# Gate and up panels of a SwiGLU layer: the high weights times high and low rows in one matmul of 512 columns

## The chip, the cores and the metric

The kernel runs on the 8 cores of one Trainium2 chip. In the FFN each core does 256 of the 2048 rows, with no exchange between cores. The time is that of the slowest core, in microseconds (us) on the device. A core has TensorE (PE in the profile; PEld is its weight loads), VectorE (DVE), ScalarE (ACT), GpSimd (POOL) and SyncE (SP), which issues most DMAs.

## The reference

A decoder layer: pooling and mLSTM mixing, cross-attention into 256 memory tokens, and a dense SwiGLU FFN, each between two RMS norms on a residual stream, in float32. The change touches the first half of the last part:

```python
def swiglu(xn, wg, wu, wd):
    return (jax.nn.silu(xn @ wg) * (xn @ wu)) @ wd
# D_MODEL = 1024, D_FF = 2816, 2048 rows
h = rmsnorm(x, g_ffn_pre[l])
x = x + rmsnorm(swiglu(h, w_gate[l], w_up[l], w_down[l]), g_ffn_post[l])
```

## The kernel before

**Split operands.** Each float32 operand of a large matmul is held as a high half, rounded to the type FR (`fp32r` in the profile), and a low half, the rest. `three` (L414 to L418) forms a product from them by three matmuls into one PSUM region: high weights times high rows (L416), high weights times low rows (L417), low weights times high rows (L418). The three lines load their weights each for itself.

**The stream of weights.** All weights come in units of 128x1024 through a list, `STREAM`. SyncE moves unit n into one of 4 raw buffers once VectorE is done with unit n - 4. ScalarE rounds it to the high half in a slot (L915), VectorE subtracts to get the low half (L1252). The FFN's units use 8 slots in a ring, 4 in `v_slots` and 4 in `w_slots`. On both engines `post(p)` does all units up to p that are not yet done, at its place in the engine's own order; VectorE waits there for ScalarE's half of each unit, and ScalarE for the raw buffer's DMA and the slot.

**The FFN.** D_FF is cut into 22 blocks of 128, index j. For each j TensorE multiplies a gate panel and an up panel (8 blocks k of 128 rows each, `three` for every k) into two PSUM banks, 128 x 256: features by the core's 256 tokens. Then, for j > 0, it does the down step of block j - 1: 2 token tiles times 2 halves of 512 columns, one `three` each (the last four blocks put off the second tile until the end). The down step waits for `act_ready`, the next gate panels for `hidden_ready`. The stream's order is gate 0, up 0, gate 1, up 1, down 0, gate 2, up 2, down 1, and so on.

The rows' own scale of the RMS norm is applied after the product. VectorE's loop over j, in its order: wait for the gate panel; product of PSUM and the broadcast scale into `silu` (L1730); `post` to gate + 6, two units in most turns; wait for the up panel; product into `hidden` (L1735); product of `hidden` and `silu` (L1737), once ScalarE has applied SiLU; low half of the activation (L1739), once ScalarE has rounded the high half; `post` to up + 6, one unit in most turns. ScalarE's loop, in its order: SiLU (L1223), `post`, rounding of the activation (L1229), `post`. `own.after(ins)` makes VectorE wait for its own instruction before the next one. The normed rows, both halves, are in `turned`, which holds [low, k, token], so that high and low rows of one k lie 2048 elements apart.

Of the kernel before, what the change touches and what calls it, by code (L numbers as in the profile page):

```python
# [14 lines left out]
ALU = mybir.AluOpType  # L15
# [4 lines left out]
P = 128  # L20
SEQ = 2048
D = 1024
KT = D // P
OWN = SEQ // CORES
# [62 lines left out]
def slot_of(n):  # L87
    name, j = STREAM[n]
    if n >= POST_AT:
        return POST_SLOTS[(n - POST_AT) % len(POST_SLOTS)]  # L90
    return {"x": X_SLOT + j % 8, "w_v": V_SLOT + j, "w_k": K_SLOT + j, "mem": MEM_SLOT + j}[name]


def post_slot(p):
    return slot_of(POST_AT + p)
# [37 lines left out]
def program(nc, t):  # L133
    with ExitStack() as es:
# [9 lines left out]
        def two_lives(name, slots):  # L144

            with nc.sbuf_tensor(f"{name}_slots", [P, slots, 2, UNIT], FR) as first:
                pass
            return first, sb(name, [P, slots * 2 * UNIT])

        spare_slots, spare = two_lives("spare", LATE_SLOT - SPARE_SLOT)  # L150
        late_slots, late = two_lives("late", SLOTS - LATE_SLOT)

        def slot(s, low):

            if s < V_SLOT:
                return w_slots[:, s, low]
            if s < X_SLOT:
                return v_slots[:, s - V_SLOT, low]
            if s < SPARE_SLOT:
                return x_slots[:, s - X_SLOT, low]  # L160
            return spare_slots[:, s - SPARE_SLOT, low] if s < LATE_SLOT else late_slots[:, s - LATE_SLOT, low]

        with nc.sbuf_tensor("turned", [P, 2, KT, OWN], FR) as turned:
# [60 lines left out]
        rx_rows = u[:, HALO:HALO + OWN]  # L224
        pair2 = lambda ap: ap.rearrange("p (e n) -> p e n", e=2)
        silu, hidden = pair2(late[:, 4096:4096 + 2 * OWN]), pair2(late[:, 4608:4608 + 2 * OWN])
        act_hi, act_lo = (late_slots[:, 0, low, 0:ACT_BUFS * OWN].rearrange("p (e n) -> p e n", e=ACT_BUFS)
                          for low in range(2))
        x_own = values_row[:, 0:TT * D].rearrange("p (i n) -> p i n", i=TT)
# [6 lines left out]
        ps = es.enter_context(nc.psum_tensor("ps", [P, 8, BANK], F32))  # L236
# [8 lines left out]
        v_done, k_done, k_turned, state_done, ss_done, rs_spread, rows_turned, cols_done, used = (  # L245
            sem(n) for n in ("v_done", "k_done", "k_turned", "state_done", "ss_done", "rs_spread", "rows_turned",
                             "cols_done", "used"))
# [23 lines left out]
        first_lo, q_out, rx_ready, gate_ready = (sem(n) for n in ("first_lo", "q_out", "rx_ready", "gate_ready"))  # L271
# [137 lines left out]
        def _(pe):  # L409
# [4 lines left out]
            def three(out, w, x, start, stop):  # L414

                nc.tensor.matmul(out, w[0], x[0], start=start, stop=False)  # L416
                nc.tensor.matmul(out, w[0], x[1], start=False, stop=False)  # L417
                return nc.tensor.matmul(out, w[1], x[0], start=False, stop=stop)  # L418
# [21 lines left out]
            def panel_w(s, k):  # L440
                return [slot(s, low)[:, k * P:(k + 1) * P] for low in range(2)]
# [240 lines left out]
            for h in range(HEADS):  # L682
                nc.tensor.matmul(ps[:, h, 0:OWN], k_t[:, h, own0:own0 + P], q_t[:, h], start=True, stop=True)
                nc.tensor.matmul(ps[:, h, OWN:PAIR], k_t[:, h, own0 + P:BLK], q_t[:, h, P:],
                                 start=True, stop=True).then_inc(s_done, 1)
# [21 lines left out]
            def share(s, i, half, k):  # L707

                p = (OUT_U, WO_U)[s] + k
                ready(POST_AT + p)  # L710
                w = [slot(post_slot(p), low)[:, half_of(half)] for low in range(2)]
                return three(ps[:, Y_BANK[s][i] + half], [turned[:, low, k, token(i)] for low in range(2)], w,
                             k == 0, k == KT - 1)
# [36 lines left out]
            for k in range(4, KT):  # L750
                for half in range(2):
                    ins = share(0, 0, half, k)
# [3 lines left out]
            for k in range(4, KT):  # L756
                ins = share(0, 1, 0, k)
# [11 lines left out]
            for q in range(HEADS):  # L769
# [3 lines left out]
                for e in range(2):  # L773
                    p = WQ_U + 2 * q + e
                    ready(POST_AT + p)
                    for k in range(KT):
                        if q == 0 and e == 0 and k % 4 == 0:

                            pe.wait_ge(h_lo, 3 + k // 4)
                        ins = three(ps[:, WQ_BANK[q], e * OWN:(e + 1) * OWN], panel_w(post_slot(p), k),  # L780
                                    [turned[:, low, k] for low in range(2)], k == 0, k == KT - 1)
# [3 lines left out]
            for heads_now in (range(HEADS - 1), (HEADS - 1,)):  # L785
                for i in range(TT):
                    for h in heads_now:
                        pe.wait_ge(query_lo, h + 1)
                        pe.wait_ge(key_lo, h + 1)
                        for e in range(2):  # L790
                            j = 2 * h + e
                            ins = three(two_banks(XS_BANK[i])[:, h * N_MEM:(h + 1) * N_MEM],
                                        [q[:, token(i)] for q in panel_of(x_q, j)], panel_of(mem_k, j), e == 0, e == 1)
# [3 lines left out]
            def memory_values(k, m, half):  # L797
                p = MV_U + k
                ready(POST_AT + p)
                at = slice((k % 4) * N_MEM + m * P, (k % 4) * N_MEM + (m + 1) * P)  # L800
                return three(ps[:, MV_BANK[m] + half], [slot(MEM_SLOT + k // 4, low)[:, at] for low in range(2)],
                             [slot(post_slot(p), low)[:, half_of(half)] for low in range(2)], k == 0, k == KT - 1)

            for k in range(KT - 2):
                for m in range(2):
                    for half in range(2):
                        ins = memory_values(k, m, half)
                ins.then_inc(used, 1)
                if k >= 4:
# [3 lines left out]
                    for c in range(KT):  # L813
                        ins = nc.tensor.transpose(tile_bank(P_BANK[i])[:, c], x_probs[i][:, c * P:(c + 1) * P], ident[:])
                    ins.then_inc(p_turned, 1)
            for half in range(2):
                for m in range(2):
                    for k in (KT - 2, KT - 1):
                        ins = memory_values(k, m, half)
# [5 lines left out]
            for q in range(HEADS):  # L825

                pe.wait_ge(mv_lo, (2, 3, 4, 4)[q])
                for j in (2 * q, 2 * q + 1):
                    for m in range(2):
                        ins = three(ps[:, 2 + q, (j % 2) * OWN:(j % 2 + 1) * OWN],  # L830
                                    [mem_v(m, low)[:, j * P:(j + 1) * P] for low in range(2)],
                                    panel_of(x_q, 2 * q + m), m == 0, m == 1)
                ins.then_inc(pv_done, 1)
            for k in range(KT):
                pe.wait_ge(o_lo, k // 2 + 1)
                for half in range(2):
                    ins = share(1, 0, half, k)
                    if k == KT - 1:
                        ins.then_inc(y_done, 1)
            for k in range(KT):  # L840
                ins = share(1, 1, 0, k)
# [5 lines left out]
            for _ in range(4):  # L847
                nc.tensor.matmul(ps[:, H_BANK[1][1]], ident[:], state[:].rearrange("p h e -> p (h e)")[:, 0:BANK],  # L848
                                 start=True, stop=True)
# [15 lines left out]
            for j in range(FF):  # L865
                if j >= 2:
                    pe.wait_ge(hidden_ready, j - 1)
                for e, name in enumerate(("w_gate", "w_up")):
                    p = FF_AT[name, j]
                    ready(POST_AT + p)  # L870
                    for k in range(KT):
                        if p == FF_U and k % 4 == 0:
                            pe.wait_ge(h_lo, 7 + k // 4)
                        if p == FF_U + 1 and k == 4:
                            spread_rx(1)
                        ins = three(ps[:, 2 + 2 * (j % 2) + e, 0:OWN], panel_w(post_slot(p), k),
                                    [turned[:, low, k] for low in range(2)], k == 0, k == KT - 1)
                    ins.then_inc(used, 1)
                if 0 < j <= LATE:
                    for i in range(TT):  # L880
                        for half in range(2):
                            ins = down(j - 1, i, half)
                    ins.then_inc(used, 1)
                elif LATE < j < FF - 1:

                    down(j - 1, 0, 0)
                    down(j - 1, 0, 1).then_inc(used, 1)
# [6 lines left out]
            for half in range(2):  # L894
                for j in range(LATE + 1, FF):
                    ins = down(j, 1, half)
# [340 lines left out]
        def _(dve):  # L1237
            own = Own(dve, dve_own)
# [329 lines left out]
            for i in range(TT):  # L1568
                by = heads_pair(h_rs[:, i]).unsqueeze(3).to_broadcast([P, 2, 2, DH])
                ins = nc.vector.tensor_tensor(heads[:, i].rearrange("p (b h) e -> p b h e", b=2),  # L1570
                                              by_pair(N_BANK[i])[:, :, :, 0:DH], by, ALU.mult)
# [128 lines left out]
            for i in range(TT):  # L1700
                post(45 if i else 43)
                dve.wait_ge(p_hi, i + 1)
                for half in range(2):
                    hi, lo = (x_q(half, low)[:, :, token(i)] for low in range(2))
                    ins = nc.vector.tensor_tensor(lo, tile_bank(P_BANK[i])[:, 4 * half:4 * half + 4], hi.bitcast(F32),
                                                  ALU.subtract)
# [18 lines left out]
            for j in range(FF):  # L1725
                e, gate, up = j % 2, FF_AT["w_gate", j], FF_AT["w_up", j]
                dve.wait_ge(used, gate + 1)
                if j >= 2:
                    dve.wait_ge(hidden_ready, j - 1)
                nc.vector.tensor_tensor(silu[:, e], ps[:, 2 + 2 * e, 0:OWN], rx_rows, ALU.mult).then_inc(gate_ready, 1)  # L1730
                post(min(gate + (6 if j else 4), POST_UNITS - 1))
                dve.wait_ge(used, up + 1)
                if j >= 2:
                    dve.wait_ge(act_ready, j - 1)
                own.after(nc.vector.tensor_tensor(hidden[:, e], ps[:, 3 + 2 * e, 0:OWN], rx_rows, ALU.mult))  # L1735
                dve.wait_ge(silu_ready, j + 1)
                nc.vector.tensor_tensor(hidden[:, e], hidden[:, e], silu[:, e], ALU.mult).then_inc(hidden_ready, 1)  # L1737
                dve.wait_ge(act_hi_ready, j + 1)
                nc.vector.tensor_tensor(act_lo[:, j % ACT_BUFS], hidden[:, e], act_hi[:, j % ACT_BUFS].bitcast(F32),  # L1739
                                        ALU.subtract).then_inc(act_ready, 1)  # L1740
                post(min(up + (6 if j else 5), POST_UNITS - 1))
# [62 lines left out]
```

## Time and profile before

| | us |
|---|---|
| median of 3 runs (lowest, highest) | 606.78 (604.51, 607.44) |
| the profiled execution | 606.65 |
| its span on the slowest core (core 2) | 604.8 |
| spans of the eight cores | 600.3 to 604.8 |
| TensorE busy | 586.3 |
| VectorE busy | 422.6 |
| ScalarE busy | 297.4 |
| granted TensorE clock, mean | 0.998 of 2.4 GHz |

The profile is of one execution on the slowest core. A matmul's record runs from its start to its modelled end, and the next one starts while it is still open, so busy times of TensorE and the mean ns of a matmul are not its price: the distance between starts is. In a row of the timeline, [0.48 <-ACT ...] is how long the engine sat idle ahead of it and who ended that.

### The profile page before, as it was taken

The numbers are of one execution on the slowest core, as the hardware profiler recorded it, in microseconds if no ns is written. First come the engines' busy times: TensorE is split into PE (matmuls) and PEld (weight loads), VectorE is DVE, ScalarE is ACT, GpSimd is POOL, SyncE is SP. The second block draws the span as 40 slices with busy tenths as digits, with TensorE's granted clock in tenths as the row PEclk, the third lists the DMA queues.
The fourth block names the chain that finished last, engine by engine and source line by source line (L and its number), as shares of the span: only waits on it lengthen the run. The fifth ranks groups of instructions, "written<-read, shape, count | busy, mean of one in ns | idle before, by whom it ended". The sixth has DMA issues, their size and how long they took to land.

```text
span 604.8 us, 9882 instructions; the slowest of 8 cores (600.3 to 604.8 us)
## 1 busy us (share of the span) xinstructions
PE 586.3 (97%) x3924; PEld 536.6 (89%) x3924; DVE 422.6 (70%) x711; ACT 297.4 (49%) x502; POOL 8.1 (1%) x24
## 2 busy tenths in 40 slices
PE   3999999999999999999999999999999999999995
PEld 3899998899899888979889988878999999999994
DVE  2839967926763599988799786778666556665665
ACT  4729552355253344447465564557444444434343
POOL 1000000000000001000000000000000000000000
PEclk9999999999999999999999999999999999999999
DMA  7732120012012103529646634623666565556411
GB/s 206 229 126 89 55 103 36 2 56 83 1 36 70 36 35 122 173 77 280 235 164 215 215 127 155 190 90 135 212 212 198 184 190 194 175 186 197 175 70 69
DMA packets 24588, 81.71 MB, mean 135 GB/s; under 512 B 2720, under 2 KB 4768, under 8 KB 24544
## 3 DMA queue, kind: packets, MB, share of 16 engines
q1 hardware_dynamic: 23136, 76.59, 38.6%
q0 software_dynamic: 1264, 4.46, 2.3%
q8 instruction: 31, 0.51, 0.3%
q14 instruction: 13, 0.11, 0.1%
q10 hardware_dynamic: 144, 0.05, 0.0%
HBM read 80.04 MB, written 1.05 MB: 134 GB/s over the span
## 4 chain that ended last, share of the span: by engine, by line
PE 90%; DVE 6%; DMA 2%; ACT 1%; issue 1%; SPq 0%; DVEq 0%; ACTq 0%
PE ps L416 23%; PE ps L418 22%; PE ps L417 22%; PE ps L427 8%; PE ps L428 7%; PE ps L502 2%; DMA raw<-in_w_k 2%; DVE conv L1376 1%; PE ps L488 1%; PE ps L525 1%; DVE v_slots L1252 1%; DVE w_slots L1252 1%; PE ps L848 1%; PE ps L513 1%; PE ps L729 1%
## 5 line engine op out<-in xcount | busy, mean ns | idle before, releaser
L1252 DVE TENSOR_TENSOR w_slots<-raw,w_slots 128x1024 fp32r<-128x1024 f32 x58 | 69.5, 1221 | 25.7 <-ACT w_slots L915 25.5
L1252 DVE TENSOR_TENSOR v_slots<-raw,v_slots 128x1024 fp32r<-128x1024 f32 (+1 forms) x59 | 70.7, 1223 | 23.6 <-ACT v_slots L915 23.4
L915 ACT ACTIVATE w_slots<-raw 128x1024 fp32r<-128x1024 f32 x58 | 59.2, 1047 | 6.0 <-DMA raw<-in_wq 3.0
L416 PE MATMUL ps<-turned,w_slots 128*128 128x256 f32 x216 | 61.2, 283 | 0.9 <-DVE turned L1631 0.9
L915 ACT ACTIVATE v_slots<-raw 128x1024 fp32r<-128x1024 f32 (+1 forms) x59 | 60.2, 1051 | 2.6 <-DMA raw<-in_w_v 1.4
L418 PE MATMUL ps<-turned,w_slots 128*128 128x256 f32 x216 | 61.1, 283 | 0.0
L417 PE MATMUL ps<-turned,w_slots 128*128 128x256 f32 x216 | 61.1, 283 | 0.0
L417 PE MATMUL ps<-turned,v_slots 128*128 128x256 f32 x200 | 56.0, 280 | 0.0
L418 PE MATMUL ps<-turned,v_slots 128*128 128x256 f32 x200 | 56.0, 280 | 0.0
L416 PE MATMUL ps<-turned,v_slots 128*128 128x256 f32 x200 | 55.9, 280 | 0.0
L427 PE MATMUL ps<-v_slots,late_slots 128*128 128x264 f32 x192 | 47.0, 287 | 0.0
L428 PE MATMUL ps<-v_slots,late_slots 128*128 128x256 f32 x192 | 46.5, 281 | 0.0
L416 PEld LDWEIGHTS ps<-turned,w_slots 128*128 128x128 f32 x216 | 41.4, 192 | 1.6 <-issue 1.1
L417 PEld LDWEIGHTS ps<-turned,w_slots 128*128 128x128 f32 x216 | 41.4, 192 | 0.4
L418 PEld LDWEIGHTS ps<-turned,w_slots 128*128 128x128 f32 x216 | 41.4, 192 | 0.0
L417 PEld LDWEIGHTS ps<-turned,v_slots 128*128 128x128 f32 x200 | 37.6, 188 | 0.4
L416 PEld LDWEIGHTS ps<-turned,v_slots 128*128 128x128 f32 x200 | 37.6, 188 | 0.4
L418 PEld LDWEIGHTS ps<-turned,v_slots 128*128 128x128 f32 x200 | 37.9, 190 | 0.0
L1376 DVE SCALAR_TENSOR_TENSOR conv<-u,columns,conv 128x512 f32<-128x512 f32 x48 | 36.1, 752 | 1.7
L427 PEld LDWEIGHTS ps<-v_slots,late_slots 128*128 128x128 f32 x192 | 36.2, 188 | 0.3 <-issue 0.3
L428 PEld LDWEIGHTS ps<-v_slots,late_slots 128*128 128x128 f32 x192 | 36.2, 188 | 0.0
L416 PE MATMUL ps<-late_slots,w_slots 128*128 128x512 f32 (+1 forms) x96 | 35.4, 369 | 0.0
(326 smaller groups left out, 1535.4 us busy)
## 6 DMA issues: line engine op xcount, KB each, us to landing
raw<-in_w_gate SPq DMA_DIRECT2D x22, 512.0 KB, 3.2
raw<-in_w_up SPq DMA_DIRECT2D x22, 512.0 KB, 4.5
raw<-in_w_down SPq DMA_DIRECT2D x22, 512.0 KB, 4.0
raw<-in_x SPq DMA_DIRECT2D x15, 512.0 KB, 3.9
raw<-in_wk SPq DMA_DIRECT2D x8, 512.0 KB, 3.6
raw<-in_w_out SPq DMA_DIRECT2D x8, 512.0 KB, 5.5
raw<-in_wq SPq DMA_DIRECT2D x8, 512.0 KB, 4.2
raw<-in_wv SPq DMA_DIRECT2D x8, 512.0 KB, 4.2
```

The lines of the kernel that those rows point to most:

```text
L416: nc.tensor.matmul(out, w[0], x[0], start=start, stop=False)
L417: nc.tensor.matmul(out, w[0], x[1], start=False, stop=False)
L418: return nc.tensor.matmul(out, w[1], x[0], start=False, stop=stop)
L427: nc.tensor.matmul(ps[:, bank, 0:VA], x[xl], w[wl][:, 0:VA], start=begin, stop=end)
L428: ins = nc.tensor.matmul(ps[:, bank + 1, 0:VW - VA], x[xl], w[wl][:, VA:VW], start=begin, stop=end)
L488: ins = nc.tensor.transpose(ps[:, bank, h * P:(h + 1) * P], k_t[:, h, i * P:(i + 1) * P], ident[:])
L502: ins = nc.tensor.matmul(out, kn[:, i % 2, h], vn[:, v_slot(n), h], start=i == 0 and h % 2 == 0, stop=i == tiles - 1 and h % 2 == 1)
L513: ins = nc.tensor.matmul(ps[:, ss_bank(n), i:i + 1], square_space[:, 0, i * P:(i + 1) * P], ones[:], start=True, stop=True)
L525: ins = nc.tensor.matmul(ps[:, M1, i * P:(i + 1) * P], col.to_broadcast([P, P]), ident[:], start=True, stop=True)
L915: ins = nc.scalar.activation(hi, data, ACT.Copy)
L1252: ins = nc.vector.tensor_tensor(lo, data, hi.bitcast(F32), ALU.subtract)
L1376: ins = nc.vector.scalar_tensor_tensor(to, tap(c), taps[:, panel, c:c + 1], to, ALU.mult, ALU.add)
```

## The change

The two banks of a j are now filled in full, 2 x 256 columns. Per k one matmul of 512 columns multiplies the high weights with the high and the low rows, the first into columns 0 to 255, the second into 256 to 511; a second one, of 256 columns, adds low weights times high rows to the first half. In the last k the order of the two is turned round. VectorE multiplies both halves by the broadcast scale in one instruction of 512 columns into a buffer `sums_of`, and adds the halves in another, of 256, both for gate and for up. The down steps, ScalarE, the stream, and every other part are as before.

```diff
+        sums_of = [pair2(late[:, 5120 + 512 * n:5632 + 512 * n]) for n in range(2)]
+        rx_both = rx_rows.unsqueeze(1).to_broadcast([P, 2, OWN])
...
-                    for k in range(KT):
+                    bank, last = 2 + 2 * (j % 2) + e, KT - 1
+                    both = lambda k, stop: nc.tensor.matmul(pair2(ps[:, bank]), panel_w(post_slot(p), k)[0], turned[:, :, k],
+                                                            start=k == 0, stop=stop)
+                    low = lambda k: nc.tensor.matmul(ps[:, bank, 0:OWN], panel_w(post_slot(p), k)[1], turned[:, 0, k],
+                                                     start=False, stop=False)
+                    for k in range(last):
...
-                        ins = three(ps[:, 2 + 2 * (j % 2) + e, 0:OWN], panel_w(post_slot(p), k),
-                                    [turned[:, low, k] for low in range(2)], k == 0, k == KT - 1)
-                    ins.then_inc(used, 1)
+                        both(k, False)
+                        low(k)
+                    low(last)
+                    both(last, True).then_inc(used, 1)
...
-                nc.vector.tensor_tensor(silu[:, e], ps[:, 2 + 2 * e, 0:OWN], rx_rows, ALU.mult).then_inc(gate_ready, 1)
+                own.after(nc.vector.tensor_tensor(sums_of[0], pair2(ps[:, 2 + 2 * e]), rx_both, ALU.mult))
+                nc.vector.tensor_tensor(silu[:, e], sums_of[0][:, 0], sums_of[0][:, 1], ALU.add).then_inc(gate_ready, 1)
...
-                own.after(nc.vector.tensor_tensor(hidden[:, e], ps[:, 3 + 2 * e, 0:OWN], rx_rows, ALU.mult))
+                own.after(nc.vector.tensor_tensor(sums_of[1], pair2(ps[:, 3 + 2 * e]), rx_both, ALU.mult))
+                own.after(nc.vector.tensor_tensor(hidden[:, e], sums_of[1][:, 0], sums_of[1][:, 1], ALU.add))
```

## Rows read from the trace of the kernel before

**Rows 1.** The page: busy us of each engine; shares of the chain that ended last.

```profile
PE 586.3 (97%) x3924; PEld 536.6 (89%) x3924; DVE 422.6 (70%) x711; ACT 297.4 (49%) x502; POOL 8.1 (1%) x24
...
PE 90%; DVE 6%; DMA 2%; ACT 1%; issue 1%; SPq 0%; DVEq 0%; ACTq 0%
```

**Rows 2.** Windows: stretch, its length, busy us per engine, clock, DMA share, GB/s.

```profile
409.00:417.00 8.00, 6.65 (x53) 6.08 (x52) 7.71 (x17) 6.86 (x14) 0.53 (x1) 1.00 0.20 63
...
427.00:470.00 43.00, 43.00 (x309) 40.49 (x308) 28.95 (x41) 20.40 (x28) 0.00 (x0) 1.00 0.65 209
```

**Rows 3.** Groups of TensorE, 411 to 590.2 us: count | busy, mean ns | idle before.

```profile
L416 PE MATMUL ps<-turned,w_slots 128*128 128x256 f32 x184 | 52.2, 283 | 0.9 <-DVE turned L1631 0.9
...
L416 PE MATMUL ps<-turned,v_slots 128*128 128x256 f32 x168 | 47.0, 280 | 0.0
```

**Rows 4.** TensorE in order of time: start, duration, what; first matmul of each kind.

```profile
452.06 0.28 PE L416 MATMUL ps<-turned,v_slots 128*128 128x256 f32 x1
...
457.66 0.40 PE L416 MATMUL ps<-w_slots,late_slots 128*128 128x512 f32 x1
...
460.39 0.28 PE L416 MATMUL ps<-turned,w_slots 128*128 128x256 f32 x1
...
466.14 0.40 PE L416 MATMUL ps<-w_slots,late_slots 128*128 128x512 f32 x1
...
491.46 0.40 PE L416 MATMUL ps<-v_slots,late_slots 128*128 128x512 f32 x1
...
494.25 0.28 PE L416 MATMUL ps<-turned,v_slots 128*128 128x256 f32 x1
```

**Rows 5.** VectorE in order of time, its first turns over j.

```profile
417.24 0.42 DVE L1730 TENSOR_TENSOR late<-ps,u 128x256 f32<-128x256 f32 x1
...
424.83 0.42 DVE L1730 TENSOR_TENSOR late<-ps,u 128x256 f32<-128x256 f32 x1
426.68 1.23 DVE L1252 TENSOR_TENSOR v_slots<-raw,v_slots 128x1024 fp32r<-128x1024 f32 x1 [1.43 <-ACT v_slots L915]
...
428.96 0.42 DVE L1735 TENSOR_TENSOR late<-ps,u 128x256 f32<-128x256 f32 x1
429.41 0.43 DVE L1737 TENSOR_TENSOR late<-late 128x256 f32<-128x256 f32 x1
430.32 0.43 DVE L1739 TENSOR_TENSOR late_slots<-late,late_slots 128x256 fp32r<-128x256 f32 x1 [0.48 <-ACT late_slots L1229]
431.27 1.22 DVE L1252 TENSOR_TENSOR w_slots<-raw,w_slots 128x1024 fp32r<-128x1024 f32 x1 [0.52 <-ACT w_slots L915]
432.41 0.42 DVE L1730 TENSOR_TENSOR late<-ps,u 128x256 f32<-128x256 f32 x1
```

**Rows 6.** ScalarE in order of time, in the same turn.

```profile
425.28 0.42 ACT L1223 ACTIVATE late<-late 128x256 f32<-128x256 f32 x1 [1.82 <-DVE late L1730]
425.60 1.04 ACT L915 ACTIVATE v_slots<-raw 128x1024 fp32r<-128x1024 f32 x1
```

**Rows 7.** Groups of VectorE, 419 to 587 us: the gate product.

```profile
L1730 DVE TENSOR_TENSOR late<-ps,u 128x256 f32<-128x256 f32 x20 | 8.5, 423 | 10.8 <-PE ps L418 10.8
```

**Rows 8.** The tile ps on VectorE (ns min/median/max, starts); a waited 512-column product and its successor.

```profile
L1680 DVE TENSOR_TENSOR vn<-ps,u x4: 683/684/685, 339.6 to 348.2; 128x512 f32<-128x512 f32 x4
...
595.56 0.69 DVE L1603 TENSOR_TENSOR late<-ps,k_t 128x512 f32<-128x512 f32 x1 [0.26 <-ACT late L1120]
596.29 0.15 DVE L127 TENSOR_SCALAR row_stat<-row_stat 128x1 f32<-128x1 f32 x1
```

**Rows 9.** TensorE in order of time: the first matmul of the down step of j = 1.

```profile
432.31 0.39 PE L416 MATMUL ps<-v_slots,late_slots 128*128 128x512 f32 x1
```

**Rows 10.** VectorE and TensorE in order of time at the FFN's end.

```profile
581.04 0.42 DVE L1730 TENSOR_TENSOR late<-ps,u 128x256 f32<-128x256 f32 x1
...
591.78 0.43 DVE L1739 TENSOR_TENSOR late_slots<-late,late_slots 128x256 fp32r<-128x256 f32 x1 [0.48 <-ACT late_slots L1229]
...
592.94 0.39 PE L416 MATMUL ps<-w_slots,late_slots 128*128 128x512 f32 x1
```

## The prediction

> **What bounds the kernel now.** I read the page's busy shares and its chain first. TensorE is busy 97% of the span and holds 90% of the chain that ended last, VectorE 6% [rows 1]. Matmuls overlap in these records, so busy is not enough; two stretches cut by the windows view say the same of the stage that the change touches: from 427 to 470 us TensorE has no gap, VectorE works 28.95 of 43.00 us (67%) and ScalarE 20.40 [rows 2]. The changed matmuls are 184 + 168 = 352 per line of `three`, with panels in two buffers [rows 3], one for each of the 22 x 2 x 8 row blocks.
>
> Next I took TensorE's pace from the starts of its matmuls. 48 matmuls of 256 columns from v_slots take 457.66 - 452.06 = 5.60 us, 116.7 ns each; 48 from w_slots 466.14 - 460.39 = 5.75 us, 119.8 ns each. Twelve of 512 columns take 460.39 - 457.66 = 2.73 us (227.5 ns each), another twelve 494.25 - 491.46 = 2.79 us (232.5 ns) [rows 4]. The 283 ns of the groups is a latency, not a price.
>
> The last view is VectorE in order of time, over one turn of its loop over j. The first turns here show it with no wait for TensorE: product of gate at 424.83, the two splits at 426.68 and (back to back) after it, product of up at 428.96, the hidden product, the low half of the activations at 430.32, one split at 431.27, next product of gate at 432.41 [rows 5]. One turn is 432.41 - 424.83 = 7.58 us, and the turn before is 424.83 - 417.24 = 7.59. In it VectorE sits still twice for 1.43 and 0.48 us and once for 0.52, always for ScalarE. These pauses are not slack: ScalarE applies SiLU at 425.28, as soon as VectorE's product is there, and only behind it, in its own order, rounds the next unit, at 425.60 [rows 6]. If VectorE's product comes later, ScalarE's rounding and with it the split come later by as much. So the turn is a rigid loop through two engines, though each looks half idle.
>
> TensorE's own turn is 24 x 2 matmuls of 256 columns and 12 of 512: (5.60 or 5.75) + (2.73 or 2.79) = 8.33 to 8.54, about 8.45 us. The spare per turn is 8.45 - 7.58 = 0.87 us. The groups confirm it: over 20 turns VectorE waited for TensorE ahead of the gate product 10.8 us in all, 0.54 a turn, the first turns (where VectorE is behind) counted with the rest [rows 7].
>
> **TensorE's part of the change.** Per k, 3 x 256 columns become 512 + 256. Nothing of the columns goes, only one weight load of three. For a w_slots panel: 3 x 119.8 = 359.4 ns before; after, 230 (the middle of 227.5 and 232.5; the moving rows lie in two runs of 256, which no row shows) + 119.8 = 349.8, so 9.6 less. For v_slots: 3 x 116.7 = 350.1 against 230 + 116.7 = 346.7, so 3.4 less. Sum: 184 x 9.6 + 168 x 3.4 = 1.8 + 0.6 = 2.3 us off TensorE. With 512 columns at 232.5 it is 1.5 us; were they as dear per column as the w_slots ones (239.6) it is -1.0. Both ends are small beside what follows, and a gain here can't show if TensorE waits.
>
> The rows say that 512 columns cost twice 256 nearly exactly. The Trainium skill ("TensorE: Matmul & The Clock Gate", Back-to-back issue gap) gives N/2.4 + 2.5 ns, that is 109.2 and 215.8 ns, 2.5 ns less for a merged pair; by it TensorE would gain 352 x 2.5 = 0.9 us. Same sign, and no different end.
>
> **VectorE's part.** In place of one product of 128x256 from PSUM, each of gate and up now has a product of 128x512 with the broadcast row and a sum of 128x256. The same product exists in the query step: 684 ns [rows 8]. It is waited for (own.after), and behind a waited 512-column product the next instruction starts 596.29 - 595.56 = 0.73 us later [rows 8]. A 256-column instruction in SBUF that something waits for passes on in 0.45 us (the hidden product, ready for ScalarE from 429.41 on, 0.45 after the product of up [rows 5]), and the old product passed on in 0.45 too (424.83 to 425.28 [rows 5, 6]). So each panel adds 0.73 + 0.45 - 0.45 = 0.73 us, and a turn 1.46. Bounds for one panel: 0.69 if the waits cost nothing, 0.85 if the product from PSUM beside a busier bank takes a tenth of a microsecond more than its row.
>
> Is it on VectorE's loop? Gate: product, sum, SiLU, rounding, split: yes, all of it lies ahead of the pause for ScalarE. Up: product, sum, hidden product, rounding of the high half, low half: yes. New turn: 7.58 + 1.46 = 9.04 us, against 8.3 to 8.45 for TensorE. The cover of 0.87 us is gone by 0.6 to 0.7 us a turn, so the order of the two turns round: VectorE sets the pace.
>
> **What is late next.** TensorE's down step of unit j-1 waits for the low half of the activations (act_ready). The first turns have little in store: the low half of j = 1 ends at about 430.32 + 0.43 = 430.75, two turns' extra is 2.92, so 433.67; its down step began at 432.31 [rows 9]. TensorE waits from j = 1 on, about 0.6 us in every turn. Behind the waiting matmul stand the next gate and up panels, but VectorE has those long in store, so this does not feed back: the loop is paced by VectorE alone. DMA follows VectorE's splits and has four raw buffers; a slower split only gives each transfer more time.
>
> **The end, counted along VectorE.** Gate product of j = 20: 417.24 + 20 x (7.585 + 1.46) = 417.24 + 180.9 = 598.1 (before: 581.04 [rows 10]). Its up product comes 4.13 us later before (428.96 - 424.83 [rows 5]) and 4.86 after: 603.0. From up's product to the end of the low half: 430.32 + 0.43 - 428.96 = 1.79, after 2.52: 605.5. For j = 21 no unit is left to split; gate product and sum take 1.16 (0.73 + 0.43): up's product at 606.7, low half done at 609.2. TensorE's last down step, which began at 592.94 [rows 10] with the low half ready at 591.78 + 0.43 = 592.2 [rows 10], begins at about 609.3. All behind it is unchanged: span 604.8 + (609.3 - 592.94) = 604.8 + 16.3 = 621.1 us. The profiled execution took 606.65 us, 1.85 outside the span; 622.9 then. It lies 0.13 below the median of 606.78, so the sum stands for the median too: **623 us**, 2.7% slower.
>
> **The rivals.**
> A. VectorE hides it, TensorE stays the bound: 606.8 - 2.3 = 604.5 us. For it: VectorE's work rises only from 67% by 1.46 / 8.45 = 17 points to 84% of TensorE's 100%. Against it: the pauses for ScalarE are of one length in every turn (1.43, 0.48, 0.52), slack would vary. It decides at 0.87 us added per turn: it needs 0.6 us of those pauses to be absorbed. 6%. The Trainium skill ("Perfetto Trace Analysis", Identifying the Most-Contended Engine) has the engine with the highest occupancy as the one to optimize; read as a forecast it gives this rival, and what VectorE's pauses show is against it.
> B. No change within 0.5%: pauses absorbed in part, so that a turn takes 8.5 to 8.6 us, 606.8 +- 3. It needs an added 0.9 to 1.0 per turn where I count 1.46. 4%.
> C. Clock: with a pause in each turn TensorE is granted 1.2 GHz in places. Its turn would be near 16.7 us, 7.7 more than VectorE's 9.04; three such turns make 646 us. Against it: from 409 to 417 TensorE worked 6.65 of 8.00 us at a granted 1.00 (2.4 GHz) [rows 2], a larger pause share than 0.6 in 9.04. 3%.
> D. The moving rows in two runs stream slower. It decides only above (9.04 - 8.35) / 16 = 43 ns a pair, a fifth of its price; below that it vanishes in TensorE's waiting. 2%, about 626 us.
> The forecast has 85%. Its own range: 0.69 to 0.85 per panel moves 2 x 21 panels by -1.7 to +5 us: 621 to 628; if turn and tail hold more slack than the first turns show, 3 us less.
>
> **Numbers.** Changes under 0.5% (3 us) can't be told from none here. The likeliest case gives the time, 623. The range 618 to 628 holds the forecast nearly whole; A, B and most of C stay outside. Slower by over 0.5%: 85 + 3 + 2 = 90, and 1 of B's edge, so 91%; same 3%; faster 6%.
>
> **What would show it.** Right: VectorE's turn near 9.04 us with the same pauses of 1.43, 0.48 and 0.52; its idle ahead of the gate product gone; a wait of TensorE of about 0.6 us for the low half (act_ready) in the down steps from j = 1 on; the last down step near 609; product 684 ns, sum 425 ns. TensorE's pair of 512 + 256 near 347 to 350 ns. Wrong: TensorE without gaps after 430 us, or ScalarE's rounding starting before SiLU, or pauses shorter than 1.43 us.

## The result, and the profile after

The changed kernel takes 622.67 us (median of 4 runs, 621.4 to 623.93), the kernel before 605.85 in the same comparison (604.51 to 607.44). The ratio is 1.0277, 95% interval 1.0240 to 1.0313: slower, by 16.8 us. 623 us were forecast. The profiled execution took 621.4 us. Some executions ran with the cores of a die at a lower clock, and a kernel's time below is the median of the others; the kernel with VectorE's side alone had only one of those and the one with an idle sum two, so these two have no interval.

The page of the kernel after, for the rows of [rows 1]: busy us of each engine with its share of the span, then the shares of the chain that ended last.

```profile
PE 588.6 (95%) x3572; PEld 518.5 (84%) x3572; DVE 451.7 (73%) x755; ACT 297.9 (48%) x502; POOL 8.1 (1%) x24
...
PE 66%; DVE 22%; ACT 7%; issue 3%; DMA 2%; DVEq 0%; SPq 0%; ACTq 0%
```

352 matmuls are gone (3924 to 3572), and VectorE works 29 us more. The page's shares still make TensorE the busiest engine by far. What has moved is the chain: TensorE from 90 to 66%, VectorE from 6 to 22%, ScalarE from 1 to 7%. The FFN's loop through the two small engines is now on it.

Windows of the kernel after (stretch, length, busy us of PE, PEld, DVE, ACT, POOL, clock, DMA share, GB/s), for [rows 2]:

```profile
427.00:470.00 43.00, 39.70 (x203) 32.84 (x202) 31.72 (x45) 16.59 (x23) 0.00 (x0) 1.00 0.59 182
602.00:608.00 6.00, 4.87 (x15) 3.88 (x15) 3.40 (x8) 2.53 (x4) 0.00 (x0) 0.72 0.00 0
```

Before, TensorE had no gap from 427 to 470; now it lacks 3.30 us in 43.00. The first wait, of 1.63 us, is in this stretch, and the idle time counts only from the end of a matmul's record, so 3.30 us is not the price of a turn; that is worked out from starts, further below. VectorE went from 67 to 74% and nothing of the page would call it the bound. VectorE in order of time, kernel after, for [rows 5]:

```profile
414.97 0.69 DVE L1738 TENSOR_TENSOR late<-ps,u 128x512 f32<-128x512 f32 x1
...
424.00 0.69 DVE L1738 TENSOR_TENSOR late<-ps,u 128x512 f32<-128x512 f32 x1
424.72 0.43 DVE L1739 TENSOR_TENSOR late<-late 128x256 f32<-128x256 f32 x1
426.58 1.23 DVE L1260 TENSOR_TENSOR v_slots<-raw,v_slots 128x1024 fp32r<-128x1024 f32 x1 [1.43 <-ACT v_slots L923]
427.72 1.22 DVE L1260 TENSOR_TENSOR w_slots<-raw,w_slots 128x1024 fp32r<-128x1024 f32 x1
428.86 0.68 DVE L1744 TENSOR_TENSOR late<-ps,u 128x512 f32<-128x512 f32 x1
429.58 0.43 DVE L1745 TENSOR_TENSOR late<-late 128x256 f32<-128x256 f32 x1
430.04 0.42 DVE L1747 TENSOR_TENSOR late<-late 128x256 f32<-128x256 f32 x1
430.94 0.43 DVE L1749 TENSOR_TENSOR late_slots<-late,late_slots 128x256 fp32r<-128x256 f32 x1 [0.48 <-ACT late_slots L1237]
431.89 1.22 DVE L1260 TENSOR_TENSOR w_slots<-raw,w_slots 128x1024 fp32r<-128x1024 f32 x1 [0.52 <-ACT w_slots L923]
433.04 0.68 DVE L1738 TENSOR_TENSOR late<-ps,u 128x512 f32<-128x512 f32 x1
...
595.62 0.68 DVE L1738 TENSOR_TENSOR late<-ps,u 128x512 f32<-128x512 f32 x1
...
602.56 0.43 DVE L1749 TENSOR_TENSOR late_slots<-late,late_slots 128x256 fp32r<-128x256 f32 x1 [0.48 <-ACT late_slots L1237]
602.90 0.68 DVE L1738 TENSOR_TENSOR late<-ps,u 128x512 f32<-128x512 f32 x1
...
603.96 0.68 DVE L1744 TENSOR_TENSOR late<-ps,u 128x512 f32<-128x512 f32 x1
...
606.04 0.43 DVE L1749 TENSOR_TENSOR late_slots<-late,late_slots 128x256 fp32r<-128x256 f32 x1 [0.48 <-ACT late_slots L1237]
```

One turn is 433.04 - 424.00 = 9.04 us (7.58 before). Product to sum is 0.72, sum to next 0.46, and the three pauses for ScalarE have the lengths they had: 1.43, 0.48, 0.52. No row here waits for TensorE. Who waited for whom on TensorE, 411 to 612 us, kernel after (us in total, times, longest):

```profile
PE ps L418 <- DVE late_slots L1749: 12.3, 20, 1.8
```

L418 is the first matmul of a `three`, here of the down step, L1749 the low half of the activation: 20 waits. The sum of 12.3 us, too, is less than the delay in the starts. TensorE in order of time, kernel after, at the first wait and at the last down steps (for [rows 9, 10]):

```profile
429.50 0.39 PE L874 MATMUL ps<-turned,v_slots 128*128 128x512 f32 x1
431.52 0.47 PE L418 MATMUL ps<-v_slots,late_slots 128*128 128x512 f32 x1 [1.63 <-DVE late_slots L1749]
...
603.13 0.47 PE L418 MATMUL ps<-w_slots,late_slots 128*128 128x512 f32 x1 [1.84 <-DVE late_slots L1749]
...
604.12 0.43 PE L419 MATMUL ps<-w_slots,late_slots 128*128 128x512 f32 x1
604.35 0.63 PE L420 MATMUL ps<-w_slots,late_slots 128*128 128x512 f32 x1
604.78 0.63 PE L418 MATMUL ps<-w_slots,late_slots 128*128 128x512 f32 x1
...
607.34 0.59 PE L418 MATMUL ps<-w_slots,late_slots 128*128 128x512 f32 x1
607.76 0.39 PE L419 MATMUL ps<-w_slots,late_slots 128*128 128x512 f32 x1
```

The down step of j = 1 could start 0.23 us behind the 512-column matmul at 429.50 and starts at 431.52. The last one, of j = 21, starts at 607.34. For the comparison of spans, the first matmul of the FFN, in the kernel before and in the kernel after:

```profile
411.12 0.36 PE L416 MATMUL ps<-turned,w_slots 128*128 128x256 f32 x1 [0.94 <-DVE turned L1631]
```

```profile
408.84 0.47 PE L874 MATMUL ps<-turned,w_slots 128*128 128x512 f32 x1 [0.94 <-DVE turned L1639]
```

### The profile page after: what moved, and what is told of

Same layout as the page of the kernel before. It is cut to its first block, busy times and chain, and to the rows that moved or that the text cites. A ratio compares the mean times of both kernels' runs of the same rounds, so it can differ in the third digit from the quotient of the medians.

```text
span 619.5 us, 9222 instructions; the slowest of 8 cores (617.7 to 619.5 us)
## 1 busy us (share of the span) xinstructions
PE 588.6 (95%) x3572; PEld 518.5 (84%) x3572; DVE 451.7 (73%) x755; ACT 297.9 (48%) x502; POOL 8.1 (1%) x24
## 4 chain that ended last, share of the span: by engine, by line
PE 66%; DVE 22%; ACT 7%; issue 3%; DMA 2%; DVEq 0%; SPq 0%; ACTq 0%
PE ps L418 15%; PE ps L420 14%; PE ps L419 14%; PE ps L429 8%; PE ps L430 8%; DVE v_slots L1260 5%; DVE w_slots L1260 4%; ACT v_slots L923 3%; DVE late L1744 2%; PE ps L504 2%; ACT w_slots L923 2%; DVE late L1745 1%; DVE late L1747 1%; DVE late_slots L1749 1%; ACT late_slots L1237 1%
## 5 line engine op out<-in xcount | busy, mean ns | idle before, releaser
L874 PE MATMUL ps<-turned,w_slots 128*128 128x512 f32 x184 | 65.3, 398 | 0.9 <-DVE turned L1639 0.9
L874 PE MATMUL ps<-turned,v_slots 128*128 128x512 f32 x168 | 59.2, 394 | 0.0
L876 PE MATMUL ps<-turned,w_slots 128*128 128x256 f32 x184 | 47.9, 281 | 0.0
L876 PE MATMUL ps<-turned,v_slots 128*128 128x256 f32 x168 | 43.6, 280 | 0.0
L874 PEld LDWEIGHTS ps<-turned,w_slots 128*128 128x128 f32 x184 | 33.9, 188 | 7.7 <-issue 1.1
L1237 ACT ACTIVATE late_slots<-late 128x256 fp32r<-128x256 f32 x22 | 9.2, 418 | 63.9 <-DVE late L1747 63.9
L876 PEld LDWEIGHTS ps<-turned,w_slots 128*128 128x128 f32 x184 | 34.7, 189 | 2.0
L874 PEld LDWEIGHTS ps<-turned,v_slots 128*128 128x128 f32 x168 | 31.0, 188 | 5.8
L418 PE MATMUL ps<-late_slots,w_slots 128*128 128x512 f32 (+1 forms) x96 | 35.4, 369 | 0.0
L429 PE MATMUL ps<-v_slots,x_slots 128*128 128x264 f32 x96 | 26.0, 306 | 8.7 <-DVE x_slots L1292 8.7
L420 PE MATMUL ps<-late_slots,w_slots 128*128 128x512 f32 (+1 forms) x96 | 34.2, 356 | 0.0
L419 PE MATMUL ps<-late_slots,w_slots 128*128 128x512 f32 (+1 forms) x96 | 34.1, 355 | 0.0
L1231 ACT ACTIVATE late<-late 128x256 f32<-128x256 f32 x22 | 9.2, 418 | 50.0 <-DVE late L1739 50.0
```

The lines of the kernel that those rows point to most:

```text
L429: nc.tensor.matmul(ps[:, bank, 0:VA], x[xl], w[wl][:, 0:VA], start=begin, stop=end)
L874: both = lambda k, stop: nc.tensor.matmul(pair2(ps[:, bank]), panel_w(post_slot(p), k)[0], turned[:, :, k], start=k == 0, stop=stop)
L876: low = lambda k: nc.tensor.matmul(ps[:, bank, 0:OWN], panel_w(post_slot(p), k)[1], turned[:, 0, k], start=False, stop=False)
L1237: nc.scalar.activation(act_hi[:, j % ACT_BUFS], hidden[:, e], ACT.Copy).then_inc(act_hi_ready, 1)
```

## The experiments

Four readings of the loss were open. The theory: a rigid loop through VectorE and ScalarE of 7.58 us a turn got 1.46 longer and passed TensorE's 8.4. Rival 1: the merged matmuls are dear. Rival 2 and 3: VectorE's added work is paid wherever it stands, or VectorE is full. VectorE's side alone, TensorE's side alone, the gate panels alone and the first reordered kernel were run together on one chip; the idle sum, the second reordered kernel and its control on another. Each group has the kernel before in it.

**Each side alone.** The changed kernel with VectorE's products as they were before. The upper half of each bank is computed and left out of the result:

```diff
...
-                own.after(nc.vector.tensor_tensor(sums_of[0], pair2(ps[:, 2 + 2 * e]), rx_both, ALU.mult))
-                nc.vector.tensor_tensor(silu[:, e], sums_of[0][:, 0], sums_of[0][:, 1], ALU.add).then_inc(gate_ready, 1)
+                nc.vector.tensor_tensor(silu[:, e], ps[:, 2 + 2 * e, 0:OWN], rx_rows, ALU.mult).then_inc(gate_ready, 1)
...
```

> TensorE as in the changed kernel (512 + 256 columns per k), VectorE as in the kernel before: one product of 256 columns for gate and for up, no sum. The product of high weights and low rows is computed but left out of the result. Theory (the loop through VectorE and ScalarE sets the pace of the changed kernel): the loop is back at 7.58 us a turn, TensorE is the bound with about 8.35, and the time is some 2.3 us under the kernel before, 603 to 604.5 us. Rival 1 (the merged matmuls are the dear part: moving rows in two runs, a full bank): the time stays near 622. Rival 2 (a merged pair saves nothing, 512 columns cost twice 256): 606 to 607.

Measured: 603.56 us against 606.10, ratio 0.9958 (0.9941 to 0.9976). TensorE has no gap from 427 to 580 us:

```profile
427.00:580.00 153.00, 153.00 (x810) 130.96 (x809) 97.01 (x133) 70.00 (x95) 0.00 (x0) 1.00 0.58 190
```

So the merged matmuls are cheaper, not dearer, and Rival 1 falls.

And the reverse, VectorE as changed, TensorE with its three matmuls:

```diff
...
-                        both(k, False)
-                        low(k)
...
+                        w = panel_w(post_slot(p), k)
+                        nc.tensor.matmul(ps[:, bank, 0:OWN], w[0], turned[:, 0, k], start=k == 0, stop=False)
+                        nc.tensor.matmul(ps[:, bank, OWN:2 * OWN], w[0], turned[:, 1, k], start=False, stop=False)
+                        ins = nc.tensor.matmul(ps[:, bank, 0:OWN], w[1], turned[:, 0, k], start=False, stop=k == KT - 1)
...
```

> VectorE as in the changed kernel (product of 512 columns, then the sum), TensorE with three matmuls of 256 columns per k as before, the second of them into the upper half of the bank. The result is the full one. Theory: VectorE's turn stays 9.04 us, TensorE's is 8.45, so the time is that of the changed kernel, 621 to 624 us, with shorter pauses of TensorE (0.6 instead of 0.7 us a turn). Rival 1 (the merged matmuls are the dear part): 606.

Measured: 620.42 us, in one execution. That is 0.6 us under the range expected (621 to 624), 14.3 above the kernel before in this group (606.10), and stands beside 621.4 of the changed kernel's profiled execution. The spans of the slowest cores are 618.6 and 619.5, the medians over the eight cores 618.1 and 618.4. Its windows and its VectorE, in order of time:

```profile
427.00:470.00 43.00, 40.34 (x277) 36.98 (x277) 31.72 (x45) 16.32 (x23) 0.00 (x0) 1.00 0.54 176
```

```profile
477.94 0.68 DVE L1735 TENSOR_TENSOR late<-ps,u 128x512 f32<-128x512 f32 x1
...
486.97 0.68 DVE L1735 TENSOR_TENSOR late<-ps,u 128x512 f32<-128x512 f32 x1
```

9.03 us a turn, and TensorE lacks 2.66 us where it lacked 3.30: its pauses are shorter, as expected, since its own turn is longer. By the turn and by the median span the loss is there without a merged matmul; the one execution can't settle the last microsecond or two.

**How much fits in.** Only the gate panels changed, up as before:

```diff
...
+                        if e:
+                            ins = three(ps[:, bank, 0:OWN], panel_w(post_slot(p), k),
+                                        [turned[:, low_half, k] for low_half in range(2)], k == 0, k == last)
+                        elif k < last:
+                            both(k, False)
+                            low(k)
...
-                own.after(nc.vector.tensor_tensor(sums_of[1], pair2(ps[:, 3 + 2 * e]), rx_both, ALU.mult))
-                own.after(nc.vector.tensor_tensor(hidden[:, e], sums_of[1][:, 0], sums_of[1][:, 1], ALU.add))
+                own.after(nc.vector.tensor_tensor(hidden[:, e], ps[:, 3 + 2 * e, 0:OWN], rx_rows, ALU.mult))
```

> Only the gate panels are changed (merged matmuls, product of 512, sum); the up panels are as before. Theory (rigid loop with a spare of 0.87 us a turn): the loop takes 7.58 + 0.73 = 8.31 us, just under TensorE's 8.40, so the added VectorE time is hidden: 605 to 608 us, TensorE without pauses after the first turns. Rival 2 (what VectorE gets to do is paid wherever it stands): half of the changed kernel's loss, 614 us. The two changed kinds of panel being alike, a time near 614 would also say that the spare was misread.

Measured: 606.06 us against 606.10, ratio 0.9993 (0.9971 to 1.0016). VectorE in order of time, one turn, and below it TensorE's waits from 409 to 612 us:

```profile
474.34 0.68 DVE L1744 TENSOR_TENSOR late<-ps,u 128x512 f32<-128x512 f32 x1
...
482.65 0.68 DVE L1744 TENSOR_TENSOR late<-ps,u 128x512 f32<-128x512 f32 x1
```

```profile
PE ps L418 <- DVE late_slots L1754: 0.6, 1, 0.6
```

The turn is 8.31 us, as counted, and TensorE waited for the low half once, 0.6 us. Half of the change costs nothing; "half the loss" (614) is excluded by the interval. VectorE's turn is now so near TensorE's (an estimate of 8.4, between the 8.46 and 8.36 measured further below) that hardly more fits. Then the same kernel with one idle sum more behind the up product:

```diff
+                own.after(nc.vector.tensor_tensor(sums_of[1][:, 0], hidden[:, e], rx_rows, ALU.add))
```

> As the run with only the gate panels changed, and on VectorE one more sum of 256 columns in SBUF, waited for, behind the up product; it goes to a scratch buffer and nothing reads it. VectorE gets 0.73 + 0.45 = 1.18 us a turn more than in the kernel before, where the changed kernel has 1.46. Theory: the turn is 7.58 + 1.18 = 8.76 us, over TensorE's 8.40, so the loop sets the pace: the changed kernel's time less 22 x 0.28 = 6.2, about 616.5 us (614 to 618). Rival (a threshold somewhere between the two changed kinds of panel, or a cost of the merged up panels themselves): 607 as with the gate panels alone.

Measured: 614.57 and 614.89 us against 605.48, so 9.3 us more by their median. VectorE in order of time, and TensorE's waits:

```profile
476.13 0.68 DVE L1744 TENSOR_TENSOR late<-ps,u 128x512 f32<-128x512 f32 x1
...
484.90 0.68 DVE L1744 TENSOR_TENSOR late<-ps,u 128x512 f32<-128x512 f32 x1
```

```profile
PE ps L418 <- DVE late_slots L1755: 5.2, 10, 1.5
```

The turn is 8.77 us. The forecast of 616.5 was from the changed kernel's median; from its profiled execution it is 621.4 - 6.2 = 615.2. Four points of one curve, then, each against the kernel before in its own group: added 0 and 0.73 us a turn cost nothing, 1.18 some 9 us, 1.46 some 17. Between the last two the slope is (621.4 - 614.57) / 0.28 = 24 turns' worth, 22 being there. The first 0.73 us a turn cost nothing, and the 0.45 us of the idle sum on top of them cost 9 us.

**Order instead of work.** The changed kernel, and in ScalarE's loop two lines change places:

```diff
+                post(min(gate + (6 if j else 4), POST_UNITS - 1))
                 act.wait_ge(gate_ready, j + 1)
                 nc.scalar.activation(silu[:, e], silu[:, e], ACT.Silu).then_inc(silu_ready, 1)
-                post(min(gate + (6 if j else 4), POST_UNITS - 1))
```

> The changed kernel, and in ScalarE's loop the rounding of the next units (those behind the gate product) stands ahead of its wait for the gate product and SiLU, not behind. No instruction is added or taken away on any engine. Theory: VectorE's pause of 1.43 us per turn goes, its turn falls from 9.04 to 7.6 us, TensorE is the bound again and its own saving shows: 603 to 605 us. Rival 3 (VectorE is the bound by the amount of its work, not by the order of the two engines): no change from the changed kernel, 622. Rival 4 (SiLU is now late behind the roundings): the pause only moves to another place, 615 to 622.

Measured: 604.23 us against 606.10, ratio 0.9965 (0.9943 to 0.9987). Once more, with more executions and beside a control that has the same two lines moved in the kernel before:

> The changed kernel with ScalarE's rounding ahead of SiLU once more, in more rounds and beside its control. Theory: TensorE is the bound and the saving of its merged pairs shows, 2.3 us by the sum: a ratio of 0.996 to the kernel before, its interval under 1. Rival: the saving seen before was chance, the interval holds 1.

> Control: the kernel before, and in ScalarE's loop the rounding of the next units ahead of its wait for the gate product and SiLU, as in the earlier run of the changed kernel. Theory: the kernel before is bound by TensorE, whose instructions are the same, so VectorE's turn falls from 7.58 to 6.15 us and nothing comes of it: within 0.3% of the kernel before. Then what the reordered changed kernel won over the kernel before is the merged matmuls'. Rival: the reordering is worth something by itself, 604 to 605 us here too.

Measured: 603.83 us for the changed kernel reordered, ratio 0.9976 (0.9960 to 0.9992; 0.996 was expected), and 605.90 for the control, ratio 1.0002 (0.9987 to 1.0017), both against 605.48. VectorE in order of time in the reordered changed kernel, one turn and, farther on, two gate products eight turns apart:

```profile
469.34 0.69 DVE L1738 TENSOR_TENSOR late<-ps,u 128x512 f32<-128x512 f32 x1 [0.73 <-PE ps L874]
470.06 0.43 DVE L1739 TENSOR_TENSOR late<-late 128x256 f32<-128x256 f32 x1
470.41 2.35 DVE L1260 TENSOR_TENSOR w_slots<-raw,w_slots 128x1024 fp32r<-128x1024 f32 x2
...
474.77 0.42 DVE L1749 TENSOR_TENSOR late_slots<-late,late_slots 128x256 fp32r<-128x256 f32 x1 [0.49 <-ACT late_slots L1237]
475.71 1.23 DVE L1260 TENSOR_TENSOR w_slots<-raw,w_slots 128x1024 fp32r<-128x1024 f32 x1 [0.52 <-ACT w_slots L923]
477.68 0.69 DVE L1738 TENSOR_TENSOR late<-ps,u 128x512 f32<-128x512 f32 x1 [0.74 <-PE ps L874]
...
486.03 0.69 DVE L1738 TENSOR_TENSOR late<-ps,u 128x512 f32<-128x512 f32 x1 [0.76 <-PE ps L874]
...
552.89 0.69 DVE L1738 TENSOR_TENSOR late<-ps,u 128x512 f32<-128x512 f32 x1 [0.76 <-PE ps L874]
```

And the control, its gate product in two turns:

```profile
471.25 0.42 DVE L1730 TENSOR_TENSOR late<-ps,u 128x256 f32<-128x256 f32 x1 [2.03 <-PE ps L418]
...
479.62 0.42 DVE L1730 TENSOR_TENSOR late<-ps,u 128x256 f32<-128x256 f32 x1 [2.05 <-PE ps L418]
```

In the control VectorE needs 8.37 - 2.05 = 6.3 us a turn (6.15 were expected) and waits out the rest; the time stays. In the reordered changed kernel the pause of 1.43 us ahead of the splits is gone. The turn is 8.34 us, 0.74 of it a wait for TensorE, so VectorE needs 7.60, as expected. In VectorE's busy time nothing has fallen; from 427 to 470 us it is higher, since the turns are shorter:

```profile
427.00:470.00 43.00, 43.00 (x229) 36.82 (x228) 35.17 (x50) 21.81 (x29) 0.00 (x0) 1.00 0.72 215
```

VectorE is 82% busy here, and TensorE runs without a gap; at 74% in the changed kernel it held TensorE up. That settles it against Rival 3: order, not work. Rival 4, a late SiLU, would have moved the pause to another place; the two that are left, 0.49 and 0.52 us, are the old ones. This kernel is 1.7 to 1.9 us under the kernel before, with both intervals under 1. The control shows that the reordering alone wins nothing (1.0002, 0.9987 to 1.0017), and so the gain is that of the merged matmuls.

TensorE sets the pace here, so its own turn can be read: (552.89 - 486.03) / 8 = 8.36 us with merged matmuls. In the kernel before, over the same eight turns, it is (547.94 - 480.29) / 8 = 8.46:

```profile
480.29 0.42 DVE L1730 TENSOR_TENSOR late<-ps,u 128x256 f32<-128x256 f32 x1 [0.69 <-PE ps L418]
...
547.94 0.42 DVE L1730 TENSOR_TENSOR late<-ps,u 128x256 f32<-128x256 f32 x1 [0.69 <-PE ps L418]
```

TensorE in the reordered changed kernel, in order of time, first matmul of each kind, for [rows 4]:

```profile
458.00 0.39 PE L874 MATMUL ps<-turned,w_slots 128*128 128x512 f32 x1
...
463.63 0.40 PE L418 MATMUL ps<-w_slots,late_slots 128*128 128x512 f32 x1
...
466.36 0.39 PE L874 MATMUL ps<-turned,v_slots 128*128 128x512 f32 x1
...
471.91 0.40 PE L418 MATMUL ps<-v_slots,late_slots 128*128 128x512 f32 x1
```

Two panels are 16 pairs: 5.63 / 16 = 351.9 ns a pair from w_slots (359.4 before, 349.8 forecast), 5.55 / 16 = 346.9 from v_slots (350.1 before, 346.7 forecast).

## Why the prediction was right, point by point

- **VectorE's loop is rigid; the pauses are not slack.** Right, and the step on which all hangs. The pauses kept their lengths in every kernel whose order was not touched, and the one in front of the splits went when ScalarE's order changed.
- **0.73 us a panel, 1.46 a turn.** Right: 0.72 and 0.46 less 0.45; 9.04 us measured, 9.04 forecast. The product is 684 ns (682 to 691) on gate and up, as the query step's row had it [rows 8].
- **The spare of 0.87 us.** Right: 8.46 - 7.58 = 0.88 by the eight turns above, and 0.73 fits, 1.18 does not. With the gate panels merged it is about 0.8, as TensorE's own turn is shorter.
- **TensorE waits in the down step, from j = 1 on, 0.6 us a turn.** Right: the down step of j = 1 starts at 431.52, 1.8 us after it could have, then a turn of 9.03 us stands against TensorE's own 8.36: 0.67 us a turn. The first wait was put too low (433.67 - 432.31 = 1.4 on the scale of before), since TensorE arrives earlier by its own saving.
- **The end, counted along VectorE.** From the first gate product to the last low half 609.2 - 417.24 = 192.0 us were forecast; 606.04 + 0.43 - 414.97 = 191.5 measured. Of the 0.5 us, 0.25 is in the twenty turns (595.62 - 414.97 = 180.65 against 180.9), and 0.2 in the last turn: from the end of the low half of j = 20 to the up product of j = 21 it is 603.96 - 602.99 = 0.97 against 1.16, since the gate product at 602.90 does not wait for the low half beside it.
- **What follows it.** This step missed by a little: the last down step was to start 0.1 us after the low half and starts 0.87 after, at 607.34 (the clock, in the last section). The two misses partly cancel: from the first gate product to the last down step the delay is 16.7 us, forecast 16.4. From there to the end the span has 619.5 - 607.34 = 12.16 us, 604.8 - 592.94 = 11.86 before; the prediction put these 0.3 us at nothing.
- **The comparison of spans.** By the slowest cores the shift is 619.5 - 604.8 = 14.7 us, not 16.3. The slowest core of before was late before the FFN began: its first FFN matmul is at 411.12, that of the slowest core after at 408.84. From that matmul to the end of the span it is 193.7 us before and 210.7 after, 17.0 more. The median over the eight cores goes from 602.15 to 618.4, 16.25 us, and the runs' medians differ by 16.8. That 623 us was met to 0.3 is in part luck: the time it was added to (606.78) lay 0.9 above the median of this comparison (605.85), and the shift was put 0.6 too low.
- **TensorE's saving.** 2.3 us were forecast, as hidden. In the reordered kernel the stage from the first gate panel to the end of the last up panel lasts 586.21 - 409.25 = 176.96 us; 590.21 - 411.12 = 179.09 before: 2.1 us. The term that was off is the w_slots pair, 7.5 ns saved instead of 9.6: 184 x 7.5 + 168 x 3.2 ns = 1.9 us. The rest, 0.2, is in two stretches of v_slots panels that were slower before (last section).
- **Rival A** falls for this order of ScalarE, and is what happens in the other one. **Rival B** falls with the interval, **Rival D** with the 603.56 us of TensorE's side alone. **Rival C** holds in a small way at the end, not in the loop, where the granted clock stayed at 1.00 (427 to 580 us).

On the rule weighed before from the Trainium skill ("TensorE: Matmul & The Clock Gate", Back-to-back issue gap), a rule for the isolated gap of a single matmul: it gave 2.5 ns saved for a merged pair; the pairs saved 3.2 and 7.5, so the sign agrees and the measurement decides on the size.

The other, of the Trainium skill's "Perfetto Trace Analysis" (Identifying the Most-Contended Engine), ranks engines by occupancy, TensorE by other shares. VectorE at 74% was the bound and at 82% was not; for a loop over two in-order engines the length of the turn decided, as its rows show it. The section Optimization Strategy of the same page of the Trainium skill has the reader look for the gaps on an engine and for what ends them. Read so, VectorE's rows show the pause of 1.43 us and ScalarE's rounding at its end.

## What to carry to other kernels

Before an engine that is "only 67% busy" gets more work, write down one turn of its loop with its waits and ask of each pause whether it would shrink if the engine came later; a pause that ends with another engine's answer to this engine's own result, or with work that the other engine does behind that answer, is part of the loop, not spare. The spare is TensorE's turn less that whole turn, and an addition is free up to it; what goes beyond it is paid times the number of turns. If such a pause is in the way, first look whether the other engine has work in its queue that does not need the answer and could stand ahead of it.

## What the runs showed of the hardware

**Weight loads and merged columns.** A pair of 512 + 256 columns is cheaper than three times 256, by 7.5 ns with weights from w_slots and 3.2 from v_slots. Two of the v_slots stretches of two panels, from 494.25 and from 561.90 us, took 5.71 us before instead of 5.60, and 5.55 and 5.56 in the reordered changed kernel; there a pair saved some 10 ns. What makes weights from w_slots dearer (119.8 against 116.7 ns a matmul before) no run here shows.

**The clock at the end of the stage.** In the changed kernel the granted clock is 0.72 from 602 to 608 us (windows of the kernel after): seven matmuls of 512 columns, from 604.35 on, run at 1.2 GHz, with starts 0.43 us apart instead of 0.23 (rows of TensorE above). Ahead of them TensorE had paused 1.84 us at 603.13, and 1.79 one turn earlier. Twelve matmuls at 0.23 us from 603.13 on would have ended near 605.9, and the last down step would have begun at 606.6, right behind the low half, instead of at 607.34: 0.8 us on this core. Seven of the eight cores show such a stretch between 590 and 608 us (a mean granted clock of 0.91 there, 1.00 on the eighth). In the kernel with VectorE's side alone, whose last two pauses of this kind on its slowest core are 1.70 and 1.80 us, two of eight show one, so a pause alone does not decide it; no run was made to tell what does.
